# Parts of two products between the last chunk's outputs and state, and the gate's sixth product between the means

## The edit

In chunk 4, a quarter of wa 3 stands ahead of every second output, and a quarter of ga 4 ahead of each head's state. Their places behind the chunk go. ga 5 moves ahead of the last two means, wa 4 ahead of the first two. ScalarE and VectorE read in the new order: ga 4's sigmoid stands ahead of the squares, branch 3 ahead of the last new state, branch 4 ahead of the normed outputs. GpSimd's order is not changed.

```diff
@@ -136,6 +136,9 @@
 
 
 CHUNK_FILL = {0: [("ga", 0)], 1: [("wa", 0), ("ga", 1)], 2: [("wa", 1), ("ga", 2)], 3: [("wa", 2), ("ga", 3)]}
+
+LAST_FILL = [("wa", 3), ("ga", 4)]
+LAST_PARTS = 4
 EARLY_A = 6
 
 
@@ -167,7 +170,7 @@
 
     o = []
     for n, (k, j) in enumerate(WT):
-        if (k, j) in ATT_FILL or k in ("ga", "wa") and j < EARLY_A - 1:
+        if (k, j) in ATT_FILL or (k, j) == ("ga", EARLY_A - 1) or k in ("ga", "wa") and j < EARLY_A - 1:
             continue
         o += [(k, 4 * j + m, n) for m in range(4)] if k == "uq" else [(k, j, n)]
         if (k, j) == ("uq", 1):
@@ -181,10 +184,13 @@
         if (k, j) == ("gv", 7):
             for c in range(NT):
                 o += [(*w, WT_INDEX[w]) for w in CHUNK_FILL.get(c, ())]
-                o += [("og", c, None), ("st", c, None)]
-
-            o += [("wa", 3, WT_INDEX["wa", 3]), ("ga", 4, WT_INDEX["ga", 4]), ("om", 0, None), ("om", 1, None),
-                  ("wa", 4, WT_INDEX["wa", 4]), ("om", 2, None), ("om", 3, None)]
+                for n, kind in enumerate(("og", "st")):
+                    if c == NT - 1:
+                        o.append((*LAST_FILL[n], WT_INDEX[LAST_FILL[n]]))
+                    o.append((kind, c, None))
+
+            o += [("wa", 4, WT_INDEX["wa", 4]), ("om", 0, None), ("om", 1, None), ("ga", 5, WT_INDEX["ga", 5]),
+                  ("om", 2, None), ("om", 3, None)]
     return o + [("x2", i, None) for i in (1, 2, 4)]
 
 
@@ -1216,6 +1222,7 @@
             for kind, j in CHUNK_FILL.get(c, ()):
                 product(kind, j)
 
+            filling = [take(*LAST_FILL[0])] if c == NT - 1 else []
             o, slot = take("og", c)
             pe.wait_ge(attT_copied, c + 1)
             state = None
@@ -1226,15 +1233,21 @@
                 pe.wait_ge(S_ready, c)
                 state = S_st
             for n in range(8):
+                if filling and n % 2 == 0:
+                    product_part(*LAST_FILL[0], filling[0], n // 2, LAST_PARTS)
                 h = n // 2
                 out = proj[:, slot, n // 4, (n % 4) * P:(n % 4) * P + L]
                 mm = pe.matmul(out, vtok[0:L, c, n * P:(n + 1) * P], attT[0:L, h, 0:L], start=True, stop=state is None)
                 if state is not None:
                     mm = pe.matmul(out, state[:, h, (n % 2) * P:(n % 2 + 1) * P], exQ1[:, h, :], start=False, stop=True)
             mm.then_inc(proj_done, 1)
+            if filling:
+                filling.append(take(*LAST_FILL[1]))
             o, slot = take("st", c)
             pe.wait_ge(kdT_copied, c + 1)
             for h in range(GH):
+                if filling:
+                    product_part(*LAST_FILL[1], filling[1], h, LAST_PARTS)
                 mm = pe.matmul(proj[:, slot, h // 2, (h % 2) * DV:(h % 2 + 1) * DV], kdT[0:L, h, :],
                                vtok[0:L, c, h * DV:(h + 1) * DV], start=True, stop=True)
             mm.then_inc(proj_done, 1)
@@ -1249,14 +1262,12 @@
             mm.then_inc(proj_done, 1)
 
 
-        product("wa", 3)
-        product("ga", 4)
+        product("wa", 4)
         o_mean(0)
         o_mean(1)
-        product("wa", 4)
+        product("ga", 5)
         o_mean(2)
         o_mean(3)
-        product("ga", 5)
         product("wa", 5)
         for j in range(EARLY_A):
             product("gb", j)
@@ -1722,6 +1733,8 @@
                     gate_value(0, "ga", j)
                 else:
                     out_of("wa", j)
+            if c == NT - 1:
+                out_of(*LAST_FILL[0])
             o, _ = out_of("og", c)
             src = proj[:, o % 2, :, :].rearrange("p a (n l) -> p (a n) l", n=4)[:, :, 0:L]
             nc.scalar.copy(gqk[:, :, c * P:c * P + L], src).then_inc(proj_read[o % 2], 1)
@@ -1743,21 +1756,20 @@
 
         ogo = OUT_INDEX["og", 4]
         act.wait_ge(proj_read[ogo % 2], ogo // 2 + 1)
-        out_of("wa", 3)
+        gate_value(0, *LAST_FILL[1])
         act.wait_ge(S_ready, NT)
         o_squares(0)
         o_squares(1)
-        gate_value(0, "ga", 4)
+        out_of("wa", 4)
         o_root(0)
         o_squares(2)
         o_root(1)
         o_squares(3)
-        out_of("wa", 4)
+        gate_value(0, "ga", 5)
         o_high(0)
         o_root(2)
         o_high(1)
         o_root(3)
-        gate_value(0, "ga", 5)
         o_high(2)
         out_of("wa", 5)
         o_high(3)
@@ -2088,6 +2100,8 @@
                     if kind == "wa":
                         branch(0, j)
                 decayed(c + 1)
+            else:
+                branch(0, 3)
             new_state(c)
 
 
@@ -2102,9 +2116,8 @@
                 last = v.scalar_tensor_tensor(og[:, n, :], og[:, n, :], g_gla[:, n:n + 1], r2[:, :], ALU.mult, ALU.mult)
             last.then_inc(og_ready, 1)
 
-        branch(0, 3)
+        branch(0, 4)
         normed_output(0)
-        branch(0, 4)
         normed_output(1)
         normed_output(2)
         normed_output(3)
```

## What the kernel has to compute

```python
cq, ckv_raw, kpe_raw, gq, gk, gv, glr, gr, ga, gb = split_cols(h @ p["w_in"])
...
o_g, s_new = gla(qg, kg, vg, la, s0)      # per block: o = qe @ s + att @ v ; s = exp(b_last) * s + kd @ v
o_b = rmsnorm(o_g, g_gla_norm) * silu(gr) # mean over each head's 256 columns
merged = sigmoid(ga) * (o_a @ w_branch_a) + sigmoid(gb) * (o_b @ w_branch_b)
x = x + merged @ w_out
x = x + hier_moe(rmsnorm(x))
```

## Baseline

| what | value |
|---|---|
| median of 3 runs | 1176.32 us |
| profiled execution's own time | 1175.42 us |
| its span | 1173.6 us |
| TensorE matmul busy | 1035.8 us (88%) |
| VectorE busy | 379.9 us (32%) |
| ScalarE busy | 280.5 us (24%) |
| GpSimd busy | 235.2 us (20%) |
| mean granted TensorE clock | 0.942 |

### One profiled run, no edit

The page is one execution under the profiler, slowest core; times in us unless marked ns, Lnnn a source line. Parts: engine busy times, 40 slices in busy tenths (PEclk is TensorE's granted clock), DMA queues, the critical chain, the costliest instruction groups (busy, mean ns, idle before and its releaser), DMA issues. The chain is left out here.

```text
span 1173.6 us, 15244 instructions
## 1 busy us (share of the span) xinstructions
PE 1035.8 (88%) x6331; PEld 719.1 (61%) x6331; DVE 379.9 (32%) x704; ACT 280.5 (24%) x445; POOL 235.2 (20%) x131
## 2 busy tenths in 40 slices
PE   2987999999998998999999889978888787778896
PEld 2976787776988888999999733333333333333332
DVE  6067323333367617422222521211111111110117
ACT  5233533436245525222211400000000000000003
POOL 3322111210422117544422001111100111100100
PEclk7988999998999979999999889999999888998898
DMA  8236011110311112334338699999999999999993
GB/s 201 73 76 215 20 54 37 51 40 19 91 54 37 45 49 68 92 101 140 90 112 347 229 356 427 427 426 426 425 429 425 429 427 427 428 427 425 426 410 144
DMA packets 109472, 267.57 MB, mean 228 GB/s; under 512 B 22478, under 2 KB 89326, under 8 KB 96195
## 3 DMA queue, kind: packets, MB, share of 16 engines
q1 hardware_dynamic: 104706, 258.06, 57.5%
q0 software_dynamic: 4704, 8.64, 1.9%
HBM read 256.12 MB, written 18.17 MB: 234 GB/s over the span
## 5 line engine op out<-in xcount | busy, mean ns | idle before, releaser
L1366 PE MATMUL proj<-we,xsT 128*64 128x512 f32 x512 | 252.2, 650 | 68.3 <-DMA we<-in_w_exp_up 62.0
L1368 PE MATMUL proj<-we,xsT 128*64 128x512 f32 x512 | 252.7, 651 | 0.0
L862 POOL TENSOR_TENSOR wlo<-raw,whi 128x1024 fp32r<-128x1024 f32 x70 | 162.5, 2321 | 422.4 <-PE proj L1000 409.8
L1366 PEld LDWEIGHTS proj<-we,xsT 128*64 128x64 f32 x512 | 73.5, 149 | 212.9 <-issue 197.6
L1000 PE MATMUL proj<-hT_hi,whi 128*128 128x272 f32 x704 | 151.7, 297 | 10.7 <-DVE hT_lo L265 8.2
L1000 PE MATMUL proj<-hT_lo,whi 128*128 128x272 f32 x704 | 149.3, 294 | 0.0
L1000 PE MATMUL proj<-hT_hi,wlo 128*128 128x272 f32 x704 | 149.0, 294 | 0.0
L1524 ACT CAST whi<-raw 128x1024 fp32r<-128x1024 f32 x70 | 69.8, 999 | 223.5 <-PE proj L1000 213.6
L2259 DVE TENSOR_TENSOR hg<-hg,proj 64x512 f32<-64x512 f32 x32 | 22.1, 690 | 312.3 <-ACT hg L1820 296.0
L1000 PEld LDWEIGHTS proj<-hT_hi,whi 128*128 128x128 f32 x704 | 113.3, 193 | 15.1 <-DVE hT_lo L265 8.3
L1820 ACT ACTIVATE hg<-proj 64x512 f32<-64x512 f32 x30 | 17.7, 591 | 424.6 <-PE proj L1368 424.6
(11 more groups left out here) (329 smaller groups left out, 1430.0 us busy)
## 6 DMA issues: line engine op xcount, KB each, us to landing
we<-in_w_exp_gate SPq DMA_DIRECT2D x31, 2048.0 KB, 32.1
we<-in_w_exp_up SPq DMA_DIRECT2D x31, 2048.0 KB, 36.6
we<-in_w_exp_down SPq DMA_DIRECT2D x31, 2048.0 KB, 38.9
raw<-in_w_in SPq DMA_DIRECT2D x43, 512.0 KB, 3.8
expert_out<-S_smp SPq DMA_DIRECT2D x1, 4352.0 KB, 14.9
x_rows<-in_x_prompt SPq DMA_DIRECT2D x8, 512.0 KB, 4.7
raw<-in_w_branch_b SPq DMA_DIRECT2D x8, 512.0 KB, 3.9
raw<-in_w_out SPq DMA_DIRECT2D x8, 512.0 KB, 4.0
```

What stands on the lines that cost most here:

```text
L862: nc.gpsimd.tensor_tensor(lo[:, 0:c], raw[n % NRAW][:, 0:c], hi[:, 0:c].bitcast(F32), ALU.subtract).then_inc(w_split, 1)
L1366: pe.matmul(proj[0:SLOTS, s, 0, :], xsT[:, k, cols], wg[:, k * FF:(k + 1) * FF], start=(k == 0), stop=(k == KD - 1))
L1368: mm = pe.matmul(proj[64:64 + SLOTS, s, 0, :], xsT[:, k, cols], wu[:, k * FF:(k + 1) * FF], start=(k == 0), stop=(k == KD - 1))
```

## Expected

TensorE at its lower clock, then VectorE's normed outputs, were taken as the limits; the 6.8 us regained turn into waits and the first wb product starts about 1 us later: 1176.3 + 1.0 = 1177.3 us, between 1172.5 and 1182.

## On the chip

Slower: a run takes 2.0% more time than it did.

The changed kernel takes 1198.53 us (median of 4 runs) against 1175.66 us beside it: ratio 1.0196, 95% interval 1.0149 to 1.0243. It is slower by about 2%, 23 us.

What follows compares the result with a forecast made beforehand.

Steps and rivals of the forecast that it cites:

- If dense parts keep the clock up: Last chunk's block on TensorE: with the clock kept up, TensorE gets back at most 6.8 us, half of 13.6 us.
- The state comes some 5 us later: End of the interleaved block: wa 3 and ga 4, about 9 us at full clock, delay the new state some 5 us.
- The first reciprocal at about 446.4 us, where it was: VectorE, after state, squares and means: the first reciprocal starts at about 446.4 us, unchanged.
- ga 4's sigmoid, with its table load of 1.28 us: ScalarE: this sigmoid, with a 1.28 us table load, holds the squares and the accumulator that wa 4 needs.
- VectorE gains 0.7 us and loses about 1.7 us before the third reciprocal: Normed outputs: branch 4 leaving gains 0.7 us; ga 5's sigmoid and two table loads ahead of the root lose about 1.7.
- What follows is dense and passes that on: TensorE after the first wb product: dense work passes on its delay of about 1 us, 1176.3 + 1.0 = 1177.3 us.
- if the clock falls all the same, about 1181 us: Slower case for the last chunk: the clock falls anyway, the state comes later still, total about 1181 us.
- The way to the other side, 1172.5 us: Faster case: state and sigmoid overlap better, the first reciprocal comes 4 us sooner, the chain keeps it: 1172.5 us.

## Review

### Why the prediction was wrong

The prediction gave 1177.3 us with a range up to 1182 us; 1198.53 us were measured. The main cause: **the last chunk's new state is ready 19.0 us later than before** (96.1 us after chunk 0's state product began, against 77.1 us), because two products stand ahead of it and TensorE does nearly the whole block at its lower clock; and the weight loads that stand behind the state's store in the DMA queue are late with it, which keeps TensorE waiting 7.5 us more.

- **"If dense parts keep the clock up": this is the step that failed.** They didn't here. In the profiled execution the granted clock fell to 0.50 at 423.3 us, 0.6 us after the first part had begun (before the change at 422.6 us, 2.0 us after the block's first matmul), and stayed there to 454.0 us, 30.7 us in place of 13.6 us. The chunk's block, from TensorE's first instruction in it to the new state, took 33.5 us in place of 13.1 us. Of these 20.4 us, 9.2 us are the two products at full clock (ga 4 took 6.1 us in the trace before, wa 3 half of that), about 10.4 us the clock (an estimate: half of the 30.2 us of busy time at 0.50, less half of the 9.3 us before), and 0.8 us are left, 0.5 us of it a wait ahead of ga 4's first part. 1.4 us less had been spent in the chunks ahead of the block, where the trace before has the clock at 0.51 from 357.7 to 361.2 us and the other one does not; nothing in the change does that. With the products whole in the same places, the low stretch in the block was 10.3 us in place of 30.7 us, and the kernel took 1186.42 us, ratio 1.0086. So with the store where the change has it, the cutting into parts, and not only the place, costs about half of the loss. All three traces with whole products had the clock low in the block for less time (3.4, 10.3 and 13.7 us) than the three with parts (20.5, 20.5 and 30.7 us; one of the 20.5 us is the run with only wa 3 in parts).
- **The Trainium skill on it.** "TensorE: Matmul & The Clock Gate", section "What's actually happening", says that a throttled clock is the default which activity releases, and that the point of change varies from run to run, as the monitor doesn't start with the kernel. That the point varies agrees with the traces: with the same instructions on TensorE, the clock came back 94.0 us after chunk 0's state product began in the changed kernel, and 86.6 us in the run that differs from it only in the place of a store. The size doesn't agree: the section has half a microsecond, the two are 7.4 us apart. Of the release by activity they show the limit: TensorE was busy for 30.2 of these 30.7 us, and that released nothing; the measurement decides.
- **"The state comes some 5 us later": the direction was right, the size was not.** The 5 us were 9 us of products ahead of the state, less what the clock would give back. It gave back nothing and took more: 19.0 us. In the one execution whose clock was low in the block for only 3.4 us (whole products, store moved, GpSimd's split first) the state was 7.4 us late.
- **"The first reciprocal at about 446.4 us, where it was": missed by 21.0 us.** Of these 19.0 us are the state's. The other 2.0 us hide a second miss: the products that stood between the state and the squares are gone from there, and should have brought the reciprocal closer to the state. In their place came a wait that the prediction never priced: from the new state to the reciprocal it took 14.8 us, 12.8 us before, and 5.4 us with the store moved. The DMA queue issues in program order, the store of the sample's state stands ahead of the loads of wa 5 and gb 0, ScalarE casts wa 5's weights ahead of ga 4's sigmoid, and the sigmoid frees wa 4's accumulator: 7.5 us. Moving the store behind gb 0's load made the wait 0.7 us and the kernel 1188.2 us, ratio 1.0097 (some of that gain is the clock's, which came back sooner there: the state was ready 3.0 us sooner). With the queue as in the change and ga 4 whole behind the state, the wait was gone too (1185.59 us, ratio 1.0095). So the order in the queue is harmless while the state is early, and a trap once it is late. Before the change wa 5's load was issued at 434.21 us, right behind the same store, and its cast came 9 us later, at 443.18 us.
- **"ga 4's sigmoid, with its table load of 1.28 us": misread.** The row is the table load for the first root. ga 4's sigmoid had no load ahead of it in either trace: ScalarE's last load was the one for ga 3's sigmoid (412.96 us before, 414.83 us after).
- **"VectorE gains 0.7 us and loses about 1.7 us before the third reciprocal": of about the right size.** From the first reciprocal to the first wb product it took 30.3 us after, 28.5 us before: 1.8 us lost against the 1.0 us forecast. Moving ga 5 alone into the old kernel cost 0.24% (0.08% to 0.41%), 2.8 us. Part of the loss is GpSimd, which does two gate multiplies ahead of the split of ga 5's weights; the prediction did not name it. With the split first, the third reciprocal followed the first within 15.0 us in place of 17.3 us, though the whole kernel's time did not move by more than its interval.
- **"What follows is dense and passes that on": right in the main.** To the first wb product 22.8 us were lost, to the first expert product 24.7 us. The experts gave 1.3 us back.
- **The branch "if the clock falls all the same, about 1181 us" named the right switch with a price far too low.** It put 3.7 us on it. The clock alone took about 10.4 us in the block, and the queue behind the late state came on top.
- **The way to the other side, 1172.5 us, is summed a little wrong.** The forecast of 1177.3 us less the 4 us is 1173.3 us. Nothing hangs on it here.

How far the prediction's path holds once these two steps are put right: in the execution with whole products, the store moved, GpSimd's split first and 3.4 us of low clock, the first reciprocal started where it did before (89.8 and 89.9 us), the first wb product 1.4 us late, and the kernel took 1178.53 us. That is one execution, the fastest of its four; their median is 1180.32 us.

What stays open: the gains of the two edits are not independent. Whole products took 12 us off with the store in place and 4 us with it moved, by medians, and the last pair of intervals overlaps. With whole products and the store moved, 0.62% (0.39% to 0.85%) is left. ga 5's move accounts for 0.24% if it costs there what it costs alone; the rest fits the state that is still 10.2 us late and the short falls of the clock after waits, but no run separates these. Nor is there a trace of the changed kernel's runs near 1194.5 us; that their clock came back earlier in the block is an inference, and some 3.5 us of such a difference can also arise ahead of the change, where the clock from 270 to 300 us was 0.72 in some traces and 0.83 in others.

### What to carry to other kernels

Before putting work ahead of a small result, list everything that waits for that result in every queue, the DMA queue above all: a store that waits for it also holds each load behind it, and a cast or a table load in a third engine's order can turn that into a wait of the busiest engine. Don't count on dense pieces between short matmuls to bring the clock back; if the work must go there, put it in one piece, or behind the result that others wait for. And price an interleaving at the clock that the trace shows for the stretch, not at the one it is meant to restore. One trace of such a stretch is not enough for that price: with the same instructions on TensorE the clock was low in this block for 3.4 us in one execution and 13.7 us in another.

### What the runs showed of the hardware

TensorE's clock stayed at 0.50 for 30.7 us while the engine was busy for all but half a microsecond; busy time by itself did not bring it back. In other runs of this stretch it was low for 20.5 us (the same parts, store moved), 20.5 us (ga 4 whole behind the state), 10.3 us (whole products), 13.7 and 3.4 us (whole products, store moved, two executions with the same TensorE instructions in the block), 17.1 us (only ga 5 moved, the block as before) and 13.6 us (before).

After a wait it fell again. In the changed kernel it was back at 1.00 at 454.0 us, when the block ended; TensorE then stood still, the clock fell at 457.4 us, and the next 6.1 us of matmuls ran at 0.52. The Trainium skill describes the same, on "TensorE: Matmul & The Clock Gate", section "HAM oscillation — how this bites in real kernels": a wait for DMA data lets the clock fall, and the next group of matmuls starts slow. All versions with ga 5 moved had two or three further low stretches of 3.4 to 10.3 us up to 500 us; the kernel before had none from 437 to 500 us.
